# VectorE's order of work in the merge's first channel block, in a decoder step on eight cores

### What does this kernel compute?

```python
h = _rms(x, g_mix) * (1 + sc_m) + sh_m
b_gate, c_gate, hc, u, v, ga, gb = jnp.split(h @ w_in, idx, axis=-1)
...                                   # ya from b_gate, c_gate, hc; yb from u, v
merged = jax.nn.sigmoid(ga) * (ya @ w_pa) + jax.nn.sigmoid(gb) * (yb @ w_pb)
x = x + gt_m * (merged @ w_out)
h2 = _rms(x, g_ffn) * (1 + sc_f) + sh_f
gate, up = jnp.split(h2 @ w_ffn_in, 2, axis=-1)
x = x + gt_f * ((jax.nn.silu(gate) * up) @ w_ffn_out)
```

### Which lines change?

Before, VectorE's order at the start of the merge was: three sums of h, the weight sums of block 1 (`w_early`), both differences of h, block 0's three branch-1 multiplications, its three branch-3 multiplications. After, it is: three sums of h, the three branch-1 multiplications, `w_early` of block 1, the first difference (h12-22), the three branch-3 multiplications; and the second difference (h21-11) stands in block 1's unit, between the two subtractions into quarter 11 and the two into quarter 22. `recombine` is cut into four functions with the same instructions, and `h_differences` into two; the FFN's use of them keeps its order. No instruction is added or taken away.

```diff
-    w_early(MERGE + 1)
     for m in range(KC):
-        if m == 0:
-            dve.wait_ge(*K.full.after(("g", 2, 0, 2)))
-            h_differences("m")
-        else:
-            w_late(MERGE + m)
-            recombine(MERGE + m, lambda s: ("c12", m, s))
+        if m > 0:
+            j = MERGE + m
+            w_late(j)
+            sums_34(j)
+            sums_134(j)
+            quarters_11(j, lambda s: ("c12", m, s))
+            if m == 1:
+                h_21_11("m")
+            quarters_22(j)
             if m < 15:
-                w_early(MERGE + m + 1)
+                w_early(j + 1)
         tick("w_in", 20 + m)
         for t in (0, 1, 2):
             branch(1, m, t)
         flush()
+        if m == 0:
+            w_early(MERGE + 1)
+            dve.wait_ge(*K.full.after(("g", 2, 0, 2)))
+            h_12_22("m")
         for t in (1, 2, 0):
             branch(3, m, t)
```

The two halves of the former `h_differences`:

```diff
+    def h_12_22(st):
+
+        _, h12, _, h22 = K.h[st]
         dve.wait_ge(*K.dved.after(("h11+12", st)))
         dve.tensor_tensor(out=h12, in0=h12, in1=h22, op=ALU.subtract).then_inc(*K.dved.done(("h12-22", st)))
+
+    def h_21_11(st):
+
+        h11, _, h21, _ = K.h[st]
+        dve.wait_ge(*K.dved.after(("h11+12", st)))
         dve.tensor_tensor(out=h21, in0=h21, in1=h11, op=ALU.subtract).then_inc(*K.dved.done(("h21-11", st)))
```

More of the change, by code:

```diff
@@ L1469, in recombine, with sums_34 @@
     def recombine(j, c12):
-        ba, bb, bc = K.banks(j)
+        sums_34(j)
+        sums_134(j)
+        quarters_11(j, c12)
+        quarters_22(j)
+    def sums_34(j):
+        _, _, bc = K.banks(j)
         for s in (0, 1):
@@ L1475, in recombine, with sums_134 @@
             dve.tensor_tensor(out=K.g2[s], in0=PS[:, bc[s], 0:QT], in1=K.g2[s], op=ALU.add).then_inc(*K.dved.done(("p3+4", j, s)))
+    def sums_134(j):
+        ba, _, _ = K.banks(j)
         for s in (0, 1):
@@ L1479, in recombine, with quarters_11 @@
             dve.tensor_tensor(out=K.q[s], in0=PS[:, ba[s], 0:QT], in1=K.g2[s], op=ALU.add).then_inc(*K.dved.done(("q", j, s)))
+    def quarters_11(j, c12):
+        _, bb, _ = K.banks(j)
         for s in (0, 1):
@@ L1483, in recombine, with quarters_22 @@
             dve.tensor_tensor(out=PS[:, bb[s], 0:QT], in0=K.q[s], in1=PS[:, bb[s], 0:QT], op=ALU.subtract).then_inc(*K.dved.done(("c11", j, s)))
+    def quarters_22(j):
+        ba, _, bc = K.banks(j)
         for s in (0, 1):
@@ L1491, in h_sums @@
             dve.tensor_tensor(out=out, in0=in0, in1=in1, op=ALU.add).then_inc(*K.dved.done((what, st)))
-    def h_differences(st):
-        h11, h12, h21, h22 = K.h[st]
+    def h_12_22(st):
+        _, h12, _, h22 = K.h[st]
         dve.wait_ge(*K.dved.after(("h11+12", st)))
         dve.tensor_tensor(out=h12, in0=h12, in1=h22, op=ALU.subtract).then_inc(*K.dved.done(("h12-22", st)))
+    def h_21_11(st):
+        h11, _, h21, _ = K.h[st]
+        dve.wait_ge(*K.dved.after(("h11+12", st)))
         dve.tensor_tensor(out=h21, in0=h21, in1=h11, op=ALU.subtract).then_inc(*K.dved.done(("h21-11", st)))
@@ L1649, in vector_program @@
     up(1, 0)
-    h_differences("f")
+    h_12_22("f")
+    h_21_11("f")
     for b, (j0, j1) in enumerate(FFN_BLOCKS):
```

### What does the profiler show before the change?

How to read it: one execution, slowest core, us unless ns; L and a number is a source line. 1 busy time by engine, 2 the same in 40 slices (tenths; PEclk the granted TensorE clock), 3 DMA queues, 4 the chain that set the end, 5 groups by cost and what they waited for, 6 DMA issues and landing times.

```text
span 1831.5 us, 35431 instructions; the slowest of 8 cores (1813.9 to 1831.5 us)
## 1 busy us (share of the span) xinstructions
PE 1746.6 (95%) x13304; PEld 1242.4 (68%) x13304; DVE 908.2 (50%) x1883; ACT 372.9 (20%) x756; POOL 131.5 (7%) x197
## 2 busy tenths in 40 slices
PE   3597999999899999999999999999999999999997
PEld 1354565466677777766678866888668886688864
DVE  0501733054655555444676534666346653466567
ACT  4324201321111222212531100111001110011122
POOL 0100001000000000000000000000000000000100
PEclk9698999999999999999999999999999999999999
DMA  9999697375666666493747744543453524544335
GB/s 253 156 143 156 123 155 134 68 131 98 119 130 130 130 125 116 82 226 108 139 75 140 128 70 85 93 75 67 66 103 74 93 49 79 93 80 83 64 65 196
DMA packets 56756, 205.99 MB, mean 112 GB/s; under 512 B 3792, under 2 KB 6352, under 8 KB 56080
## 3 DMA queue, kind: packets, MB, share of 16 engines
q0 software_dynamic: 48000, 174.08, 54.4%
q1 hardware_dynamic: 8160, 29.27, 4.7%
q10 hardware_dynamic: 432, 0.38, 0.1%
HBM read 367.94 MB, written 9.84 MB: 206 GB/s over the span
## 4 chain that ended last, share of the span: by engine, by line
PE 88%; DMA 9%; DVE 1%; issue 1%; ACT 0%; POOL 0%; DVEq 0%; SPq 0%; ACTq 0%; POOLq 0%
PE PS L635 40%; PE PS L763 18%; PE PS L371 16%; PE PS L692 6%; PE PS L592 3%; DMA ring<-w_ada 3%; PE PS L486 2%; DMA ring<-w_in 2%; DMA ring<-w_out 2%; DMA R<-xT 1%; PE PS L390 1%; PE PS L406 1%; DMA ring<-w_fi 1%; DVE R L1672 0%; PE PS L419 0%
## 5 line engine op out<-in xcount | busy, mean ns | idle before, releaser
L635 PE MATMUL PS<-R,ring 128*128 128x272 bf16 x3648 | 431.9, 279 | 0.0
L635 PEld LDWEIGHTS PS<-R,ring 128*128 128x128 bf16 x3648 | 356.4, 98 | 66.2
L635 PE MATMUL PS<-R,X 128*128 128x272 bf16 x2736 | 329.2, 280 | 5.4 <-DVE MISC L1507 4.6
L635 PEld LDWEIGHTS PS<-R,X 128*128 128x128 bf16 x2736 | 267.8, 98 | 59.0 <-issue 6.7
L371 PE MATMUL PS<-R,ring 128*128 128x363 bf16 (+2 forms) x1504 | 237.6, 319 | 1.7 <-DMA ring<-w_out 1.0
L371 PEld LDWEIGHTS PS<-R,ring 128*128 128x128 bf16 x1504 | 146.8, 98 | 88.2 <-issue 5.2
L1547 DVE SCALAR_TENSOR_TENSOR R<-PS,modT,R 128x363 f32<-128x363 f32 x160 | 95.2, 595 | 121.5 <-PE PS L763 94.6
L763 PE MATMUL PS<-SCR,ring 128*128 128x363 bf16 (+1 forms) x672 | 131.1, 318 | 0.0
L763 PE MATMUL PS<-MISC,ring 128*128 128x363 bf16 (+1 forms) x672 | 131.0, 318 | 0.0
L692 PE MATMUL PS<-R,ring 128*128 128x363 bf16 (+1 forms) x768 | 123.4, 318 | 0.0
L1460 DVE TENSOR_TENSOR X<-ring 128x1024 bf16<-128x1024 bf16 x171 | 107.6, 684 | 11.3 <-DMA ring<-w_in 6.0
(11 more groups left out here) (206 smaller groups left out, 1780.6 us busy)
## 6 DMA issues: line engine op xcount, KB each, us to landing
ring<-w_ada POOLq DMA_DIRECT2D x48, 1024.0 KB, 11.0
ring<-w_fi POOLq DMA_DIRECT2D x44, 1024.0 KB, 8.9
ring<-w_in POOLq DMA_DIRECT2D x31, 1024.0 KB, 12.4
ring<-w_fo POOLq DMA_DIRECT2D x24, 704.0 KB, 6.7
R<-xT SPq DMA_DIRECT2D x4, 2180.0 KB, 22.8
R<-xT SPq DMA_DIRECT2D x8, 1088.0 KB, 40.3
ring<-w_pab POOLq DMA_DIRECT2D x16, 512.0 KB, 7.8
yT<-R SPq DMA_DIRECT2D x16, 362.5 KB, 2.8
```

The lines of the kernel that those rows point to most:

```text
L635: ins = pe.matmul(PS[:, b, 0:QT], lhsT=left[:, k, :], rhs=right[:, k, QT * s:QT * s + QT], start=first and k == 0, stop=k == 7, skip_group ...
```

### How fast was the old version?

| what | value |
|---|---|
| time, median of 3 runs | 1831.03 us (1829.31 to 1833.45) |
| the profiled execution's own time | 1833.33 us |
| its span on the slowest core (core 4) | 1831.5 us |
| TensorE busy | 1746.6 us (95%) |
| VectorE busy | 908.2 us (50%) |
| ScalarE busy | 372.9 us (20%) |
| DMA, mean over the span | 112 GB/s |
| chain that ended last | TensorE 88%, DMA 9%, VectorE 1% |
| spans of the cores | 1813.9 to 1831.5 us |

### Faster or slower?

The kernel needs nearly the same time, 0.46% less.

The change is faster. Timed beside the kernel before, the ratio was 0.9954 (95% interval 0.9937 to 0.9970), which is 8.4 us of 1831; timed once more in the last experiment it was 0.9963 (0.9947 to 0.9979), 6.8 us of about 1836. In microseconds the two intervals run from 5.5 to 11.5 and from 3.9 to 9.7. The profiled execution took 1823.59 us, the shortest one 1821.92 us. Some executions of both kernels, in which one die or both ran at a lower clock, took up to 2,165 us; ratios here leave them out.

A forecast was written before the change was run, and what follows sets the result against it. TensorE was taken to bound this stretch, stalled on the slowest core by VectorE's order. 4.64 us idle plus 2.36 us slow clock minus 0.25 us new wait gave 6.75 us saved: 1824.3 us, range 1821.8 to 1827.5.

The forecast's parts named there:

- The idle time and the clock: In front of p4 on the slowest core: 4.64 us of TensorE idleness and 2.36 us of half-clock products would go.
- The price of the second difference: Block 1's gates: 2.42 us of VectorE work between the quarters delays p6, giving back some 0.25 us.
- That the next banks come free just in time: Behind p4: branch-3 multiplications end at about 460.2 and 460.7 us, before p3's and p1's turns at 460.9 and 461.8.
- That the gain reaches the end: After the stall: nothing later absorbs the 7.0 us; all four stalled cores gain and no unstalled one becomes slowest.
- The strongest way to end slower: Next pa and pb panel or later loads some 7 us late, clock falling: about 1834 us; slower by over 0.2%: 0.02.
- That the other four cores (0, 3, 5 and 7) don't stall: At p4's wait: only cores 1, 2 and 6 share the slowest core's stall, 4.6 to 5.5 us.

### Why was the prediction right?

**The main cause.** Some cores reach the merge later than the others: in the profile before, four cores began block 0's branch 1 (`ya @ w_pa`, three tiles) at 446.2 to 450.1 us and the other four at 439.4 to 442.5. On the late ones TensorE stood idle for 4.6 to 5.5 us in front of p4, the first of the seven products that make block 1's gates. p4 writes the PSUM bank of the first branch-1 tile of block 0, and VectorE, which had to multiply that tile out first, had three weight sums (behind a weight panel still on its way by DMA) and two differences of h, 2.42 us each, ahead of the multiplication in its order. With the multiplications first and the second difference moved behind them into block 1, the way from the start of block 0's branch 1 to that of block 1's, called the unit here, took 21.72 us on the late cores and not 27.4 to 28.8. Most of this hangs on the work that stood in front, not on the panel: with the multiplications put back behind the weight sums and their panel, but still ahead of both differences, the unit was 22.7 to 23.8 us, so that position costs 1 to 2 of the 6.7 us.

The profile before shows VectorE idle for 5.98 us in front of the weight sums. For the last 3.8 us of them the first tile was ready, by an estimate: after the change VectorE starts on it 1.59 us after branch 1 begins, which would be at 451.7 us on core 4 before, and the sums began at 455.48 us. The Trainium skill, "TensorE: Matmul & The Clock Gate", section "Architectural detail: the array is 16× 32×32, not 1× 128×128", says that VectorE's queue is strictly first in, first out. The trace agrees: the multiplication began only at 461.97 us, behind all that stood ahead of it in the order, though VectorE was idle for part of that time.

**The idle time and the clock, 4.64 + 2.36 us: right.** The prediction added up, for the slowest core, 4.64 us of TensorE's idle time and 2.36 us by which 48 products ran slower behind it (8.08 us where the next block's took 5.72), and took off 0.25 us for a new wait. Both terms went. That the second belonged to the first was shown by leaving the old order in place and giving TensorE other products during the wait: the 48 products behind it then took 5.72 us at a granted clock of 1.00, where the kernel before had 7.0 to 8.4 us on the late cores with stretches at 0.50. The same page of the Trainium skill, section "What's actually happening", has the clock throttled by default and released by activity, with the levels 1.2 and 2.4 GHz; the trace agrees, with 0.50 after the idle time and 1.00 before it.

**The price of the second difference, 0.25 us: right in kind, a little high.** With 2.42 us of VectorE's work now in the middle of block 1's gates, the last of the seven products (p6) waited 0.16 us, 0.17 at most, on the slowest core as elsewhere.

**That the next banks come free just in time: right, and needed.** Behind p4, the products p3 and p1 write banks that branch 3 (`yb @ w_pb`) held; the prediction had the first of them free 0.7 us ahead of its turn. On the slowest core no wait showed there. With the branch-1 multiplications first but both differences ahead of branch 3's, a wait came back 24 products later, as 1.3 to 2.5 us in front of p3's second half, with a fallen clock on three of five late cores; the unit was 22.8 to 25.7 us. With the second difference moved alone and the multiplications behind the first difference, p4 waited 1.6 to 2.5 us and the unit was 23.5 to 26.1 us. Each part alone saved some 4 us, both together 6.7: they are two gates in a row. The margin is thin: when the changed kernel was timed again, the core that came last of all, at 454.65 us, waited 0.76 us at this second gate.

**That the gain reaches the end: right, with an open end.** The prediction said that nothing behind the merge's first blocks would take the gain back. The part of the span behind block 1's branch 1 was 1352.9 us on the slowest core before and 1352.8 us after. The strongest way to end slower that it named, the next panel of `w_pa` and `w_pb` coming late, did not happen: block 1's branch 1 began at 468.91 us without a wait. A later load coming late, with a fall of the clock, did happen when the changed kernel was timed again: the slowest cores, 6 and 7, waited 3.19 and 2.70 us for a panel of the output projection and needed 1361.0 and 1360.1 us for that part. The change need not be the reason: the late cores of the kernel before wait for that panel too (0.47 to 1.92 us), and one of its executions, of 1846.22 us, has cores 6 and 7 at 1844.4 and 1843.2 us and no other above 1832.5.

**That the other four cores (0, 3, 5 and 7) don't stall: nearly right.** Cores 3, 5 and 7 of the kernel before waited 0.98, 0.45 and 0.15 us at the same place, without a fall of the clock.

**The time.** 6.75 us were predicted. The first comparison gave 8.4 us and the second 6.8 us. The unit on the slowest core gave 6.8 us; the two profiled executions lie 9.8 us apart, because the slowest core also arrived 2.9 us earlier, ahead of everything that the change touches. The prediction did not allow for that, so how near the measured time came to 1824.3 us is in part luck; how near the unit came is not.

### What carries over to other kernels?

An engine that works in order should first do what frees a bank or a slot that another engine is about to write, and only then long work of its own (twice 2.42 us here, most of the gain) and what waits for a transfer (1 to 2 us of it); a gap of idleness in front of such a wait is where ready work belongs. When a chain of waits is opened, look for the next gate behind it: here one reordering alone moved the wait from the first product to the fourth group of eight products and gave only some 4 of 6.7 us. With independent cores the time is set by the late ones, so read the wait on each core, and measure a change of 0.4% on the stretch that it touches as well as on the whole.

### What did the runs show of the hardware?

- Idle times of nearly the same length had different ends. TensorE's clock fell after waits of 2.06, 2.25, 2.35, 2.46 and 2.51 us, and held after 1.63, 2.13 and 2.49 us, all within block 1's seven products. In the same way, in front of an output panel, it fell after 1.96 us on one core and held after 2.57 us on another of the same execution. A wait of about 2 us can therefore cost 1.7 us more (24 products in 4.61 us against 2.94, or 48 in 7.39 us against 5.72) or nothing.
- Which cores come late changes from execution to execution (1, 2, 4 and 6 in the profile before; 1, 3, 5 and 6 after), and so does how late: 446.2 to 455.0 us.
- In three profiled executions cores 6 and 7 arrived late within 1.5 us of each other, and in each both needed 3 to 9 us more for the remainder (1355.8 to 1361.0 us); in the longest case a longer wait for an output panel, the slow products behind it and the slow landing of the last stores made up 7.0 of 7.9 us. Cores 0 and 1, late but 2.7 us apart in another execution, did not (1353.5 and 1353.1 us). That the transfers of two neighbouring cores get in each other's way would fit, but was not tried.
